# A two-layer decoder step on one core: the retention layer's values turned among the products, its rotation on GpSimd, its norms on ScalarE, its state updates spread over the head

## Chip, cores and metric

The kernel runs on one core of a Trainium2 chip. The metric is the device time of one execution in microseconds (us). TensorE (PE in the rows) multiplies matrices into PSUM, of which there are eight banks here; VectorE (DVE), ScalarE (ACT) and GpSimd (POOL) compute elementwise; SyncE (SP) issues DMAs, as ScalarE does too. All data are f32; each projection is made of three single-pass products of high and low parts.

## The reference

One inference step of two layers over a prompt of 512 tokens and a sample group of 8 x 8 tokens, 576 tokens (`T`) in all, width 2048. Layer 0 is differential attention and is not touched. Layer 1 is retention with 8 heads, keys 256 wide and values 512 wide. For each head:

```
q, k = rotate(h @ Wq, pos), rotate(h @ Wk, pos) / 16     # x1*cos - x2*sin | x1*sin + x2*cos
v, g = h @ Wv, h @ Wg                                    # 512 wide
# prompt: chunks of 128 tokens
scores = (q @ k.T) * decay
o      = scores @ v + (q @ state) * exp(log_g * (i + 1))
state  = exp(log_g * 128) * state + k_dec.T @ v
# sample: the same for 8 sequences of 8 tokens, each with a state of its own (256 x 512) that is read and returned
y      = x + rms_norm((head_rms_norm(o) * silu(g)) @ Wout)
```

## The kernel before

**A list of stages.** The host part of the program makes one list of stages (`plan`, L800). Every engine walks through this list and emits its own part of each stage, so the list is the order of work on every engine's queue. `c.before(name)` is the count of a semaphore at the end of all stages ahead of this one in the list, `c.done(name)` the count with it, `c.after(stage, name)` the count after a named stage. An engine that waits for `c.before(...)` therefore waits for all earlier stages that touch the semaphore, whichever of them the data need.

**Inputs of layer one.** The q, k, v and g of a head are six blocks of 256 columns (steps 0 to 5; the values are steps 2 and 3). The blocks of most heads are made by `Products`: for each block seven half-size products (`product`, 24 matmuls of 288 columns each) and sums. A product's weights are split into high and low parts by ScalarE and VectorE (`quad_split`), and each product but the third is drained by ScalarE (products 0 and 4, `half_act`) or by VectorE (`half_dve`) into `staged`. Two blocks alternate between the two halves of `staged` and the banks 0 to 2 and 3 to 5; banks 6 and 7 are free then. `mixed_store` (L1618) sends a finished block transposed (features by tokens) to DRAM, `retention_inputs`. Head 0's first four blocks and head 7's last four are made by plain projections (`in1`) before and after. Before the products, GpSimd makes four sums of 2304 elements (`x_rec`, L2365) for them.

**The heads.** `layer_one` (L614) is a list of 656 projection tiles, each of six matmuls of 288 columns: 128 for head 7's inputs (`FILL`), and then the output projection of layer one, 64 tiles (`PER_HEAD`) for each head's part. Four k-tiles are a weight chunk: eight tiles of the list. In the list's third tile of each chunk the next chunk is split (`split_w`: high part on ScalarE, L1534, low part on VectorE, L1849), and the chunk three ahead is loaded by SyncE (`load_w`, which waits for the splits before it). Output steps are drained by VectorE (`evacuate`, L1871) after the fifth and the eighth tile of eight; the bank that is drained at the fifth is needed again by the first tile of the next eight.

Between the tiles stand the stages of the heads, put there by `retention_work(h, stored)` (L560): `put(t, ...)` places a stage ahead of tile `64 h + BASE + t`, with `BASE` 8. Before the change a head goes like this (t in brackets). SyncE loads the values `rv4` (-40), q and k (-20), and the head's tables. VectorE rotates q and k (`rope`, -12 to -3): per tensor two operations of 576 elements and two of 1152. TensorE turns the values to rows (`natural` with "r", 0 to 9, 20 transposes in six groups, all through bank 7, each copied by ScalarE to `rvn`). Then `rs_keys` (13: the sample's scores, k turned, on VectorE also q with decay), `pad_rows` (14: 8 small DMAs that ScalarE issues, which spread the sample's rows over partitions), and `rs_mask` (22). The four chunks c follow at a distance of 9 tiles: `ret_scores` (15 + 9c: bank 4, drained by VectorE, and k turned in bank 5, drained by ScalarE with the decay), `ret_out` (18 + 9c: bank 6, copied and squared by ScalarE) and `ret_state` (19 + 9c: banks 4 and 5, VectorE). `silu_g` is at 24. At 48 come the mean squares (VectorE, then GpSimd's power), at 51 to 54 `ret_norm` on VectorE (L2195), one for each row tile of 128 tokens, and at 54, 57, 60, 63 `gate` (four transposes in bank 6 or 7, multiplied with silu(g) by VectorE, L2216) with its store three tiles later. The sample part is at 56: `rs_out` reads the eight states `Sin`; its norm is at 63, its gate at 67. The updates of the states `rs_state` are at 65, 69, 73 and 77: each is four matmuls in the banks 4 to 7 and four scaled additions by VectorE (L2203), and each waits for all four banks to be drained before. From 73 on ScalarE issues the stores of the eight states (`store_state`, 512 KB each), and 22 to 43 of the head before them their successors are loaded. Since a head lasts longer than 64 tiles, the end of one head (updates, stores) lies among the first stages of the next (its `natural`, `rs_keys`).

The functions that the diff touches, with what calls them:

## Time and profile before

| | us |
|---|---|
| median of 3 runs | 3679.14 (3670.4 to 3679.67) |
| the profiled execution | 3678.48 |
| its span, first to last instruction | 3675.8 |
| TensorE busy (matmuls) | 3404.7, 93% |
| VectorE / ScalarE / GpSimd busy | 2191.4 / 1093.5 / 100.1 |
| products of layer one | 1783 to 2673 |
| heads of layer one | 2673 to about 3640, then the last norm |
| mean granted clock of TensorE | 0.976 |

In the rows below, a stretch of the profile has for each engine the busy time and (x) the number of instructions. PEclk is the clock that TensorE was granted, as a share of full speed, 2.4 GHz; 0.5 is 1.2 GHz. In a row of the timeline the first number is the start, the second the time that the instructions of the row took together, and the bracket at the end says how long the engine stood idle before it and what released it. Matmuls overlap: the distance of two starts is the price of one, not its duration. A matmul of 512 f32 columns appears as two records.

### The profile page before, as it was taken

The page shows a single profiled execution, that of the slowest core. Times are in us where ns is not written, and L with a number is a line of the kernel's source. Part 1 is how long each engine was busy: PE and PEld are TensorE (multiplying, and loading weights), DVE is VectorE, ACT ScalarE, POOL GpSimd, SP SyncE. Part 2 cuts the span into 40 slices and gives each one's busy share as a digit, 9 for nine tenths or more (in the row PEclk, how much of TensorE's full clock was granted, in tenths as well). Part 3 has the DMA queues.
Part 4 walks back from the last instruction along what each step waited for, and adds up shares of the span by engine and source line. Part 5 has one row for each costly group of instructions (what it writes and reads, how often), then busy time and mean ns, then how long its engine had stood idle before and what let it go on. Part 6 is the DMA issues. An engine that isn't in the chain of part 4 may idle for free.

```text
span 3675.8 us, 65361 instructions
## 1 busy us (share of the span) xinstructions
PE 3404.7 (93%) x25284; PEld 3005.9 (82%) x25284; DVE 2191.4 (60%) x3311; ACT 1093.5 (30%) x1606; POOL 100.1 (3%) x91
## 2 busy tenths in 40 slices
PE   7999999999999998888999999999988888888897
PEld 7988887787788777687999999999976666666687
DVE  4466566656656665265677777677734445555565
ACT  4222222222222322133433333333322322222223
POOL 1000000000000000022000000000000000000000
PEclk9999999999999999999999999999999999999999
DMA  5466888788788877644233333333355545555444
GB/s 179 152 208 214 286 268 266 252 288 268 258 274 284 277 257 246 197 164 159 89 118 118 124 130 124 124 119 118 117 170 199 174 150 176 196 198 191 165 157 144
DMA packets 497126, 698.18 MB, mean 190 GB/s; under 512 B 37041, under 2 KB 295218, under 8 KB 493682
## 3 DMA queue, kind: packets, MB, share of 16 engines
q1 hardware_dynamic: 419010, 593.18, 49.4%
q10 hardware_dynamic: 77392, 100.55, 7.7%
q8 instruction: 201, 3.29, 0.4%
q0 software_dynamic: 416, 0.28, 0.1%
q14 instruction: 107, 0.88, 0.1%
HBM read 593.36 MB, written 98.96 MB: 188 GB/s over the span
## 4 chain that ended last, share of the span: by engine, by line
PE 80%; DVE 10%; issue 4%; DMA 3%; ACT 2%; SPq 1%; DVEq 0%; POOL 0%; ACTq 0%; POOLq 0%
PE low_banks L1230 53%; PE high_banks L1230 25%; PE high_banks L1233 3%; DVE WL L1849 2%; DVE area L2203 2%; DMA area<-in_cache_v 1%; ACT WH L1534 1%; SPq L1135 1%; DVE area L1945 1%; DVE x_rows L1871 1%; DMA WR<-in_w_in_ret 1%; ACT XH L1534 0%; ACT area L1591 0%; DVE area L2134 0%; DVE XL L1854 0%
## 5 line engine op out<-in xcount | busy, mean ns | idle before, releaser
L1230 PE MATMUL low_banks<-XH,WH 128*128 128x288 f32 (+2 forms) x4632 | 1143.3, 314 | 59.2 <-DVE WL L1849 32.1
L1230 PE MATMUL low_banks<-XH,WL 128*128 128x288 f32 (+2 forms) x4632 | 1075.6, 300 | 0.0
L1230 PE MATMUL low_banks<-XL,WH 128*128 128x288 f32 (+2 forms) x4632 | 1074.8, 300 | 0.0
L1230 PEld LDWEIGHTS low_banks<-XH,WH 128*128 128x128 f32 x4632 | 782.6, 193 | 195.6 <-issue 140.1
L1230 PEld LDWEIGHTS low_banks<-XL,WH 128*128 128x128 f32 x4632 | 785.7, 193 | 0.0
L1230 PEld LDWEIGHTS low_banks<-XH,WL 128*128 128x128 f32 x4632 | 785.3, 193 | 0.0
L1230 PE MATMUL high_banks<-area 128*32 128x256 f32 (+9 forms) x4720 | 637.7, 471 | 66.1 <-issue 14.1
L1230 PEld LDWEIGHTS high_banks<-area 128*32 128x32 f32 (+3 forms) x4720 | 273.7, 139 | 292.7 <-issue 212.7
L1849 DVE TENSOR_TENSOR WL<-WR,WH 128x1024 fp32r<-128x1024 f32 x273 | 347.2, 1272 | 272.1 <-ACT WH L1534 266.1
L1534 ACT ACTIVATE WH<-WR 128x1024 fp32r<-128x1024 f32 x273 | 288.2, 1056 | 483.8 <-PE low_banks L1230 401.0
L1945 DVE STREAM_TRANSPOSE area<-area 128x512 f32<-128x512 f32 x512 | 334.9, 691 | 113.2 <-PE high_banks L1230 64.9
L1534 ACT ACTIVATE area<-high_banks 128x512 f32<-128x512 f32 (+2 forms) x224 | 118.5, 535 | 845.9 <-PE high_banks L1233 585.1
L2085 DVE TENSOR_TENSOR WL<-area,WH 128x1024 fp32r<-128x1024 f32 x187 | 229.2, 1225 | 143.6 <-ACT WH L1534 141.4
L1534 ACT ACTIVATE WH<-area 128x1024 fp32r<-128x1024 f32 x188 | 199.9, 1063 | 258.3 <-DVE area L2079 151.1
L1233 PE MATMUL high_banks<-eye_sb,area 128*128 128x128 f32 (+2 forms) x984 | 163.7, 288 | 121.8 <-DVE area L2203 56.1
L1233 PEld LDWEIGHTS high_banks<-eye_sb,area 128*128 128x128 f32 (+2 forms) x984 | 120.8, 146 | 149.0 <-issue 109.8
L2079 DVE TENSOR_TENSOR area<-area 128x1024 f32<-128x1024 f32 x160 | 196.1, 1226 | 21.4 <-DVE third L2085 0.5
L1230 PE MATMUL high_banks<-mixes,WH 128*128 128x288 f32 x864 | 172.6, 294 | 0.0
L1230 PE MATMUL low_banks<-mixes,WH 128*128 128x288 f32 x848 | 169.4, 294 | 0.0
L2085 DVE TENSOR_TENSOR third<-area,third 128x1024 fp32r<-128x1024 f32 x93 | 114.0, 1226 | 88.0 <-ACT third L1534 87.1
L2319 POOL TENSOR_TENSOR area<-area,power 128x1 f32<-128x1 f32 (+4 forms) x67 | 52.8, 789 | 3524.0 <-DVE area L1820 3102.3
L1591 ACT ACTIVATE area<-low_banks 128x288 f32<-128x288 f32 (+2 forms) x192 | 78.9, 411 | 225.1 <-PE low_banks L1230 218.0
(178 smaller groups left out, 3184.4 us busy)
## 6 DMA issues: line engine op xcount, KB each, us to landing
area<-in_cache_k SPq DMA_DIRECT2D x512, 256.0 KB, 4.7
area<-in_cache_v SPq DMA_DIRECT2D x512, 256.0 KB, 5.3
area<-in_w_in_ret SPq DMA_DIRECT2D x161, 512.0 KB, 5.8
WR<-in_w_in_attn SPq DMA_DIRECT2D x136, 512.0 KB, 5.5
out<-area ACTq DMA_DIRECT2D x73, 512.0 KB, 3.9
WR<-in_w_out_ret SPq DMA_DIRECT2D x66, 512.0 KB, 3.9
area<-in_state_ret SPq DMA_DIRECT2D x64, 512.0 KB, 9.5
retention_inputs<-area ACTq DMA_DIRECT2D x48, 576.0 KB, 2.9
```

The costliest lines, as they stand in the source:

```text
L1135: sp.dma_start(Vr[t:128:GROUP, half * GROUP:(half + 1) * GROUP, :], cv[page, :, pair * 512:(pair + 1) * 512].rearrange("a (o j) n -> j (a ...
L1230: return nc.tensor.matmul(out, a, b, start=start, stop=stop, skip_group_check=True)
L1233: return nc.tensor.matmul(out, a, ident[0:n, 0:n], start=True, stop=True, is_transpose=True, skip_group_check=True)
L1534: return nc.scalar.activation(out, in_, ACT.Copy, scale=scale)
L1591: last = nc.scalar.activation(dst[:, lo:hi], bank[2 * cb + b][:, 0:hi - lo], f)
L1849: v.tensor_tensor(WL[:, slot, :, :], spare_chunk if spare else WR[:, slot, :, :], WH[:, slot, :, :].bitcast(f32), SUB).then_inc(sem["w_lo" ...
L1871: last = v.tensor_tensor(dst[:, lo:hi], bank[2 * cb + b][:, 0:hi - lo], dst[:, lo:hi], ADD)
L1945: v.transpose(KTs[:, :, 128 * (u % 2) + 32 * pp:128 * (u % 2) + 32 * pp + 32], Kr[:, slot, :].rearrange("p (m i) -> p m i", i=32)).then_in ...
L2079: v.tensor_tensor(to, a, b, op).then_inc(sem["quad_sums"], 1)
L2085: v.tensor_tensor(lo, quad(r, what), hi.bitcast(f32), SUB).then_inc(sem["w_lo"], 1)
L2203: v.scalar_tensor_tensor(out=mine, in0=mine, scalar=decay8[:, g:g + 1], in1=bank[4 + j][:, :], op0=MUL, op1=ADD).then_inc(sem[f"drained{4 ...
L2319: nc.gpsimd.tensor_tensor(out, a, power[0:R, 0:n], ALU.pow).then_inc(sem[name], 1)
```

## The change

The values are turned to rows when they are made: `turn_v` stands behind products 0, 1 and 2 of the following block (for head 0 among the projection before and the first products, for head 7 among its projection), through the banks 6 and 7, with a copy by ScalarE to `vstage`, and `store_v` sends rows of tokens to a new tensor `retention_values`. A head loads them ready (`load_rvn`). `natural` with "r" and the load of `rv4` are gone. The rotation moves to GpSimd, as five operations for each tensor (four of 576 elements, one of 1152). `ret_norm` moves to ScalarE. `BASE` is 16. In the head's list `rs_keys` is at 9, `pad_rows` at 10, `rs_out` at 21, an update at 24, 33, 42 and 50, the sample's norm at 30, its gate at 55, the other gates at 58 to 67. The state stores are issued by SyncE, even ones at 37 to 43, odd ones at 55 to 61, and the loads are at -12 to -3 and 4 to 13. `x_rec` stands at tile 104 in place of 40, its four parts in another order, and each `x_mix` waits for the part that it needs. The first two weight chunks behind the products go to spare places. The diff, cut to its core:

```diff
-BASE = 8
+BASE = 16
...
+        if n and self.pairs[n - 1][2] is not None:
+            h, hh = self.pairs[n - 1][2]
+            if i < 3:
+                out.append(Stage("turn_v", j=i, o=1 - n % 2))
+            if i == 3:
+                self.stores[mixed_row(h, 2 + hh)] = Stage("store_v", h=h, hh=hh)
+                out.append(self.stores[mixed_row(h, 2 + hh)])
+        elif i == 0 and n:
             out += self.store(n - 1)
...
+def turn_values(stores, h, hh, o, at):
+    stages = [Stage("turn_v", j=j, o=o) for j in range(3)] + [Stage("store_v", h=h, hh=hh)]
+    stores[mixed_row(h, 2 + hh)] = stages[3]
+    return {t: [x] for t, x in zip(at, stages)}
...
-        put(-40, loads["v"])
         put(-20, loads["q"], loads["k"])
+        put(-17, loads["v"])
         put(-14, Stage("load_head"))
         for k in range(8):
-            put(22 + 3 * k, Stage("load_state", b=2 * (k % 4) + k // 4))
+            put((-12, 4)[k // 4] + 3 * (k % 4), Stage("load_state", b=2 * (k % 4) + k // 4))
+    else:
+        put(-8, Stage("load_head"))
     for which in range(2):
-        for part in range(3):
-            put(-12 + (8 if h == 0 else 0) + 5 * which + 2 * part, Stage("rope", which=which, part=part))
-    for hh in range(2):
-        for j in range(3):
-            put(5 * hh + 2 * j, Stage("natural", what="r", hh=hh, j=j))
-    put(10, loads["g"])
-    put(24, Stage("silu_g"))
-    put(13, Stage("rs_keys"))
-    put(14, Stage("pad_rows"))
-    put(22, Stage("rs_mask"))
+        put(-13 + which, Stage("rope", which=which))
+    put(8, loads["g"])
+    put(22, Stage("silu_g"))
+    put(9, Stage("rs_keys"))
+    put(10, Stage("pad_rows"))
+    put(17, Stage("rs_mask"))
+    put(21, Stage("rs_out"))
+    put(27, Stage("ret_rstd", t=4, n=1))
+    put(30, Stage("ret_norm", t=4))
     for c in range(4):
-        put(15 + 9 * c, Stage("ret_scores", c=c))
+        put(14 + 9 * c, Stage("ret_scores", c=c))
         put(18 + 9 * c, Stage("ret_out", c=c))
         put(19 + 9 * c, Stage("ret_state", c=c))
-    put(49, Stage("store_state_p"))
+        put(24 + 9 * c - (c == 3), Stage("rs_state", g_=c // 2, e=c % 2))
+    for j in range(4):
+        put(37 + 2 * j, Stage("store_state", b=2 * j))
+        put(55 + 2 * j, Stage("store_state", b=2 * j + 1))
+    put(50, Stage("store_state_p"))
     put(48, Stage("ret_rstd", t=0, n=4))
+    put(55, Stage("gate", t=4))
+    put(58, Stage("store_ret", t=4))
     for t in range(4):
         put(51 + t, Stage("ret_norm", t=t))
-        put(54 + 3 * t, Stage("gate", t=t))
-        put(57 + 3 * t, Stage("store_ret", t=t))
-    put(56, Stage("rs_out"))
-    put(59, Stage("ret_rstd", t=4, n=1))
-    put(63, Stage("ret_norm", t=4))
-    put(67, Stage("gate", t=4))
-    put(70, Stage("store_ret", t=4))
-    for g in range(2):
-        for e in range(2):
-            put(65 + 4 * (2 * g + e), Stage("rs_state", g_=g, e=e))
-        for j in range(4):
-            put(73 + 8 * g + 2 * j, Stage("store_state", b=2 * j + g))
+        put(58 + 3 * t, Stage("gate", t=t))
+        put(61 + 3 * t, Stage("store_ret", t=t))
     kt = CH * (h % 2)
-    put(96 if h == 0 else 84, Stage("load_x", part=h % 2, kt=kt, row=CH * h, width=T, layer=1))
+    put(88 if h == 0 else 82, Stage("load_x", part=h % 2, kt=kt, row=CH * h, width=T, layer=1))
     for k in range(CH):
-        put(105 + 4 * k, Stage("split_x", part=h % 2, kt=kt + k, width=T))
+        put(97 + 4 * k, Stage("split_x", part=h % 2, kt=kt + k, width=T))
...
-    rec = lambda q, buf: [Stage("x_rec", q=q, buf=buf)]
+    recs = {buf: Stage("x_rec", q=q, buf=buf) for buf, q in ((3, (1, 1)), (1, (0, 1)), (2, (0, 0)), (4, (1, 0)))}
     at = {3: lambda: n.transpose(2), 4: lambda: n.square(3), 8: lambda: n.scale(3), 12: lambda: n.square(4), 20: lambda: n.transpose(3),
-          24: lambda: n.scale(4), 36: lambda: n.transpose(4), 40: lambda: rec((0, 0), 2) + rec((1, 0), 4) + rec((1, 1), 3) + rec((0, 1), 1),
+          24: lambda: n.scale(4), 36: lambda: n.transpose(4), 104: lambda: list(recs.values()),
...
+    turns = turn_values(proj.stores, 0, 0, 0, (164, 167, 170, 174))
     for t in range(6 * 32):
-        out += at[t]() if t in at else []
+        out += (at[t]() if t in at else []) + turns.get(t, [])
...
+    late = turn_values(proj.stores, 0, 1, 1, (0, 1, 2, 3))
+    prods.late_turn = [late[m][0] for m in range(4)]
...
-    begun = last.load(0), last.load(1)
-    begun[0][0].a["spare"] = begun[1][0].a["behind_products"] = True
-    opening = {9: [Stage("load_rope")], 4: begun[0], 2: begun[1]}
+    last.spares = {0: 0, 1: 1}
+    begun = [last.load(n) for n in range(3)]
+    begun[1][0].a["behind_products"] = begun[2][0].a["behind_products"] = True
+    opening = {9: [Stage("load_rope")], 4: begun[0] + begun[1], 2: begun[2]}
...
-    inputs[at:at] = [Stage("split_w", slot=1, spare=True)] + last.load(2)
-    inputs += [Stage("relay_area"), Stage("pads"), Stage("load_head")] + [Stage("load_state", b=2 * (k % 4) + k // 4) for k in range(8)]
+    inputs[at:at] = [Stage("split_w", slot=1, spare=0)]
+    inputs += [Stage("relay_area"), Stage("pads")] + [Stage("load_state", b=2 * (k % 4) + k // 4) for k in range(8)]
...
-            def load_v4(g, stored):
+            def load_rvn(g, stored):
                 wait_stored(stored)
-                sp.wait_ge(sem["w_used"], c.before("w_used"))
-                sp.wait_ge(sem["full7"], c.before("full7"))
-                row = mixed_row(g, 2)
-                sp.dma_start(rv4[:], mixed_d[row:row + 512, :].rearrange("(e p) t -> p e t", p=128)).then_inc(sem["v4_in"], 16)
+                for n in ("w_used", "full4", "full5", "full6", "padded_in"):
+                    sp.wait_ge(sem[n], c.before(n))
+                cols = slice(512 * g, 512 * g + 512)
+                sp.dma_start(rvn[:, 0:4, :], values_d[0:SEQ, cols].rearrange("(t p) n -> p t n", p=128)).then_inc(sem["rvn_in"], 16)
+                sp.dma_start(rvn[0:SMP, 4, :], values_d[SEQ:T, cols]).then_inc(sem["rvn_in"], 16)
...
+            def store_state(g, b):
+                for n in range(4, 8):
+                    sp.wait_ge(sem[f"drained{n}"], c.before(f"drained{n}"))
+                sp.dma_start(st_out[g + b * HEADS], Sin[:, b, :].rearrange("p (e v) -> p e v", e=2)).then_inc(sem[f"state_out{b}"], 16)
...
+            def turn_v(g, j, o):
+                for d in ("proj0_drained", "proj1_drained", "half_act", "half_dve"):
+                    pe.wait_ge(sem[d], c.before(d))
+                n = 6 + j % 2
+                free(n)
+                for t, R in TILES[2 * j:2 * j + 2]:
+                    for cb in range(2):
+                        at = (t % 2) * 256 + cb * 128
+                        last = tr(bank[n][0:R, at:at + 128], staged[:, 2 * o + cb, t * 128:t * 128 + R])
                 last.then_inc(sem[f"full{n}"], 1)
 
...
+            def turn_v(g, j, o):
+                n = 6 + j % 2
+                act.wait_ge(sem[f"full{n}"], c.done(f"full{n}"))
+                act.wait_ge(sem["vn_out"], c.before("vn_out"))
+                if j < 2:
+                    ins = copy(vstage[:, 2 * j:2 * j + 2, :], bank[n][:, :].rearrange("p (a b) -> p a b", a=2))
+                else:
+                    ins = copy(vstage[0:SMP, 4, :], bank[n][0:SMP, 0:256])
+                ins.then_inc(sem[f"drained{n}"], 1)
+
+            def store_v(g, h, hh):
+                for n in ("drained6", "drained7"):
+                    act.wait_ge(sem[n], c.before(n))
+                cols = slice(512 * h + 256 * hh, 512 * h + 256 * hh + 256)
+                act.dma_start(values_d[0:SEQ, cols].rearrange("(t p) n -> p t n", p=128), vstage[:, 0:4, :]).then_inc(sem["vn_out"], 16)
+                act.dma_start(values_d[SEQ:T, cols], vstage[0:SMP, 4, :]).then_inc(sem["vn_out"], 16)
 
...
+            def ret_norm(g, t):
+                act.wait_ge(sem["o_rstd"], c.before("o_rstd"))
+                copy(oN[:, t, :], oN[:, t, :], scale=rst[:, 5 + t:6 + t]).then_inc(sem["o_scaled"], 1)
...
-            def ret_norm(g, t):
-                dve.wait_ge(sem["o_rstd"], c.before("o_rstd"))
-                v.tensor_scalar(oN[:, t, :], oN[:, t, :], rst[:, 5 + t:6 + t], None, MUL).then_inc(sem["o_normed"], 1)
...
+            def rope_(g, which):
+                mine = (rqT, rkT)[which]
+                cos, sin = [rope[:, n * T:(n + 1) * T].rearrange("p (o t) -> p o t", o=1) for n in range(2)]
+                pool.wait_ge(sem["kz_ready"], c.before("kz_ready"))
+                pool.wait_ge(sem[f"qk_in{which}"], c.before(f"qk_in{which}"))
+                pool.wait_ge(rope_in, 16)
+                tt = nc.gpsimd.tensor_tensor
+                o.link(tt(rt[:, 0, :], mine[:, 1, :], sin[:, 0, :], MUL))
+                o.link(tt(rt[:, 1, :], mine[:, 0, :], sin[:, 0, :], MUL))
+                o.link(tt(mine[:], mine[:], cos.broadcast_to([128, 2, T]), MUL))
+                o.link(tt(mine[:, 0, :], mine[:, 0, :], rt[:, 0, :], SUB))
+                tt(mine[:, 1, :], mine[:, 1, :], rt[:, 1, :], ADD).then_inc(sem["rotated"], 1)
+                pool.wait_ge(sem["rotated"], c.done("rotated"))
```

## Rows read from the trace of the kernel before

**Rows 1.** Busy time by stage: stretch, length, engines, clock, DMA share, GB/s.

```profile
1783.00:2660.00 877.00, 877.00 (x6629) 877.00 (x6630) 620.84 (x630) 323.33 (x355) 0.00 (x0) 1.00 0.36 120
...
2705.00:3545.00 840.00, 714.27 (x4378) 572.25 (x4378) 428.18 (x673) 209.17 (x350) 22.48 (x16) 0.94 0.51 173
```

**Rows 2.** TensorE's waits, 2705 to 3545: total us, times, longest.

```profile
PE high_banks L1233 <- DVE area L2203: 56.1, 28, 3.3
```

**Rows 3.** Timeline of TensorE, one head, and a gate three heads later.

```profile
3081.46 0.76 PE L1233 MATMUL high_banks<-eye_sb,area 128*128 128x128 f32 x4 [3.56 <-DVE area L2195]
...
3114.99 0.63 PE L1233 MATMUL high_banks<-eye_sb,area 128*128 128x128 f32 x4 [2.98 <-DVE area L2203]
...
3132.01 0.42 PE L1230 MATMUL high_banks<-area 128*64 128x64 f32 x4 [1.01 <-DVE area L2203]
...
3132.74 0.50 PE L1230 MATMUL low_banks<-XH,WH 128*128 128x288 f32 x2
...
3140.22 1.10 PE L1230 MATMUL high_banks<-area 128*128 128x512 f32 x2 [1.24 <-issue]
...
3409.04 0.67 PE L1233 MATMUL high_banks<-eye_sb,area 128*128 128x128 f32 x4 [3.55 <-DVE area L2195]
```

**Rows 4.** Timeline of TensorE and VectorE: one state update.

```profile
3101.57 1.14 PE L1230 MATMUL high_banks<-area 32*128 32x512 f32 x8
...
3102.81 2.72 DVE L2203 SCALAR_TENSOR_TENSOR area<-area,high_banks 128x512 f32<-128x512 f32 x4 [1.59 <-PE high_banks L1230]
```

**Rows 5.** TensorE by stretch in the same head: length, busy, clock, DMA, GB/s.

```profile
3082.00:3086.00 4.00, 4.00 (x16) 0.59 0.00 0
...
3140.00:3177.00 37.00, 36.77 (x211) 1.00 0.78 279
```

**Rows 6.** Timeline of TensorE around a group of four transposes.

```profile
3093.49 0.60 PE L1233 MATMUL high_banks<-eye_sb,area 128*128 128x128 f32 x4
3093.84 0.51 PE L1230 MATMUL low_banks<-XH,WH 128*128 128x288 f32 x2
```

**Rows 7.** Timeline in the products: two products end and are drained.

```profile
1808.45 3.34 PE L1230 MATMUL high_banks<-mixes,third 128*128 128x288 f32 x24
1808.70 0.41 ACT L1534 ACTIVATE area<-low_banks 128x288 f32<-128x288 f32 x1 [2.09 <-PE low_banks L1230]
...
1811.63 0.43 PE L1230 MATMUL high_banks<-mixes,WH 128*128 128x288 f32 x2
...
1812.06 0.46 DVE L2096 TENSOR_TENSOR area<-high_banks,area 128x288 f32<-128x288 f32 x1
```

**Rows 8.** Timeline of ScalarE behind the DMA issues of `pad_rows`.

```profile
3139.65 0.47 ACT L1534 ACTIVATE area<-high_banks,area 128x256 f32<-128x256 f32 x1 [6.25 <-issue]
...
3142.57 1.05 ACT L1534 ACTIVATE WH<-WR 128x1024 fp32r<-128x1024 f32 x1
```

**Rows 9.** Timeline of VectorE: weight split, drain of an output step.

```profile
3143.72 1.23 DVE L1849 TENSOR_TENSOR WL<-WR,WH 128x1024 fp32r<-128x1024 f32 x1 [5.33 <-ACT WH L1534]
...
3146.19 0.94 DVE L1871 TENSOR_TENSOR x_rows<-low_banks,x_rows 128x288 f32<-128x288 f32 x2
```

**Rows 10.** Timeline of ScalarE: copy behind `rs_out`, and the silu.

```profile
3090.04 0.60 ACT L1534 ACTIVATE area<-high_banks 128x512 f32<-128x512 f32 x1 [12.96 <-PE high_banks L1230]
...
3147.84 2.13 ACT L1634 ACTIVATE area<-area 128x2304 f32<-128x2304 f32 x1 [4.22 <-PE low_banks L1230]
```

**Rows 11.** Timelines of GpSimd and VectorE, between the layers.

```profile
1639.74 4.55 POOL L2359 TENSOR_TENSOR area<-area 128x2048 f32<-128x2048 f32 x1
...
1672.97 23.30 POOL L2365 TENSOR_TENSOR area<-XH,XL 128x2304 f32<-128x2304 f32 x4 [11.46 <-DVE XL L2286]
...
1674.46 22.89 DVE L1849 TENSOR_TENSOR WL<-WR,WH 128x1024 fp32r<-128x1024 f32 x4 [1.56 <-ACT WH L1534]
```

**Rows 12.** Landing times: the states' loads (64), then q and k (16).

```profile
DMA to landing us min/median/max: 3.9/9.5/14.1
...
DMA to landing us min/median/max: 3.9/6.7/8.4
```

More of the change, by code:

```diff
@@ L109, in adds @@
         return {f"proj{a['cb']}_drained": 1, **({f"mixed_out{a['hh']}": 16} if a.get("row") is not None and a["cb"] and a["pieces"][-1][2] == T else {})}
+    if k == "turn_v":
+        return {f"full{6 + a['j'] % 2}": 1, f"drained{6 + a['j'] % 2}": 1}
     if k == "load_quads":
@@ L122, in adds @@
     if k == "rope":
-        return {"rotated": 1} if a["part"] == 2 else {}
+        return {"rotated": 1}
     if k == "load_x_tile":
@@ L549, in layer_one_inputs @@
     for m in range(prods.count):
-        out += (prods.split(m + 2) if m else []) + prods.product(m) + after.get(prods.count - m, [])
+        out += (prods.split(m + 2) if m else []) + prods.product(m) + (prods.late_turn[m:m + 1] if m < 4 else []) + after.get(prods.count - m, [])
     return out + prods.store(len(prods.pairs) - 1)
@@ L623, in layer_one @@
                norm_last(last))
+    for hh in range(2):
+        at = merge(at, turn_values(proj.stores, HEADS - 1, hh, hh, [32 * hh + t for t in (36, 39, 42, 46)]))
     out = []
@@ L765, in plan_projections @@
     for s, span in order:
-        proj.step("in1", column(0, s), rows, xs, span=span, after_sums=span is not None, kind="in1", hh=s % 2, row=mixed_row(0, s))
+        proj.step("in1", column(0, s), rows, xs, span=span, after_sums=span is not None, kind="in1", hh=s % 2, row=None if s in (2, 3) else mixed_row(0, s))
     return proj
@@ L780, in plan_last @@
     for s in range(2, 6):
-        proj.step("in1", column(HEADS - 1, s), list(range(0, KT, CH)), list(range(KT)), kind="in1", hh=s % 2, row=mixed_row(HEADS - 1, s))
+        proj.step("in1", column(HEADS - 1, s), list(range(0, KT, CH)), list(range(KT)), kind="in1", hh=s % 2, row=None if s in (2, 3) else mixed_row(HEADS - 1, s))
     for part in range(HEADS):
@@ L808, in plan @@
     todo = [(h, s) for h in range(HEADS) for s in range(6)][4:-4]
-    prods = Products([(column(h, s), mixed_row(h, s)) for h, s in todo], {})
+    prods = Products([(column(h, s), mixed_row(h, s), (h, s - 2) if s in (2, 3) else None) for h, s in todo], {})
     segs.append(Segment(norm_between(proj, prods)))
@@ L1519, in x_tr @@
                     last.then_inc(sem["xt_full"], 1)
-            run(pe, c, dict(project=project, product=lambda bank, **a: product(bank_=bank, **a), products_end=products_end, scores=scores, p_transpose=p_transpose, pv=pv, o_transpose=o_transpose,
+            run(pe, c, dict(project=project, product=lambda bank, **a: product(bank_=bank, **a), products_end=products_end, turn_v=turn_v, scores=scores, p_transpose=p_transpose, pv=pv, o_transpose=o_transpose,
                                   natural=natural, place_q=place_q, qk=qk, soft_new=soft_new, e_transpose=e_transpose, e_new=e_new_, mix=mix,
@@ L1748, in store_state_p @@
                 act.dma_start(sp_out[g], Sp[:]).then_inc(sem["sp_out"], 16)
-            def store_state(g, b):
-                for n in range(4, 8):
-                    act.wait_ge(sem[f"drained{n}"], c.before(f"drained{n}"))
-                act.dma_start(st_out[g + b * HEADS], Sin[:, b, :].rearrange("p (e v) -> p e v", e=2)).then_inc(sem[f"state_out{b}"], 16)
             def store_ret(g, t):
@@ L2105, in product_drain, with x_mix @@
                 dve.wait_ge(sem["half_dve"], c.done("half_dve"))
-            def x_mix(g, to, half):
-                dve.wait_ge(sem["x_recs"], c.before("x_recs"))
+            def x_mix(g, to, half, rec):
+                dve.wait_ge(sem["x_recs"], c.after(rec, "x_recs"))
                 t1, t2, t3, t4 = [mix_raw[i][:, 4 * half:4 * half + 4, :] for i in (1, 2, 3, 4)]
```

120 lines of the change are left out of this document (53 added, 67 removed).

## The prediction

> **What bounds the kernel now.** I read the busy times of all engines by stage first [rows 1]. TensorE is the bound nearly everywhere. While the products of layer one run it is busy all the time, at full clock and with 0.36 of the DMA engines' time used: whatever is put among the products costs its full price. In the stretch of the heads it is busy 714 of 840 us and its mean granted clock is 0.94. There is the slack that a new order can win.
>
> It stands idle for 840 - 714.3 = 125.7 us there [rows 1]; the waits of TensorE say for what, with 56.1 us in 28 waits for one line of VectorE, the state update, at the head [rows 2]. The timeline of one head shows each of them [rows 3]. First comes the gate, which waits for the norms on VectorE (3.56 us). Then the transposes of the values wait, once for a gate's drain (2.4, row not shown) and three times for the state update `rs_state` just before (L2203: 1.98, and twice 2.98, of which one is shown), since the transposes (`natural`) wait for bank 7, the last that an update drains. Its four scaled additions take 2.72 us [rows 4], and the next transposes come one tile later. Then `rs_keys` and `ret_scores` wait (1.01 and about the same), and the first `ret_out` (1.24). Together some 17 us of a head; a head takes (3409.04 - 3081.46) / 3 = 109.2 us [rows 3].
>
> The clock comes on top. After the waits of 3.56, 1.98, 2.98 and 2.98 us the granted clock falls: 0.59 over 4 us behind the first, so 1.2 GHz for (1 - 0.59) / 0.5 x 4 = 3.3 us of them, and the same comes behind the waits of 1.98 and 2.98 us. A mean of 0.94 over 840 us is 840 x 0.06 / 0.5 = 100 us at 1.2 GHz, some 30 such drops, four a head. They cost at most half their length, 50 us; as TensorE isn't always at work in them I take 45, 1.5 us each. The waits of 1.0 to 1.24 us are followed by no drop: the clock is 1.00, 2.4 GHz, over the 37 us behind them [rows 5].
>
> **What goes.** In `retention_work` an update now stands between the chunks, and no transposes follow it; the norms go to ScalarE, and the gate stands three places after the last of them. So the named waits go: -126 us, and with them up to -45 us of clock. The transposes of the values leave the heads, 20 for each. Four of them push the projection matmuls back by 3093.84 - 3093.49 = 0.35 us, and the next pair is 0.08 slower, 0.43 [rows 6]; two about 0.26. A half head is 0.43 + 0.43 + 0.26 = 1.12 us, a head 2.3. Seven heads leave this stretch (the last one's stay): -16 us. In all 187 us can be won in layer one. What is left of a head is 109.2 - 17 - 6 - 2.3 = 84 us.
>
> **What comes among the products.** There `turn_v` stands behind `product` and its `product_drain`, and waits for `half_act` and `half_dve` as counted before it. That includes the drain of the product just issued. TensorE, which now starts the next product without a pause, must wait. For the first turn: the next product starts at 1808.45, the ScalarE copy of product 0 ends at 1808.70 + 0.41 = 1809.11, so about 0.7 us. For the second: next product 1811.63, VectorE's addition ends 1812.06 + 0.46 = 1812.52, so 0.9 us [rows 7]. The third has no drain before it. With the transposes: 0.7 + 0.9 + 1.1 and 0.1 to restart is 2.8 us for each column block of values, 12 of them (heads 1 to 6): +34 us. Head 0's two: one among the tiles of the projection before (1.1), one among the first products (2.8): +4. I price these waits fully; they are as short as those that no drop followed [rows 3, 5]. Sum +38 us.
>
> **New waits in a head.** I follow ScalarE's queue. `pad_rows` issues 8 small DMAs there. Before, it stands four positions ahead of the weight split. Now it is at position 26 of the 64, in the list directly ahead of `split_w` of that position, with `rs_keys` one before. From the start of `rs_keys` (3132.01) to the first ScalarE work behind the issues (3139.65) is 7.6 us [rows 3, 8]. Then the high part of the weights 1.05 [rows 8], VectorE's low part 1.23 [rows 9], and 0.1 of handing over: 10.0 us. Behind this split on VectorE stands the drain of the step (`evacuate`, 0.95 [rows 9]), and tile 32 needs both: 11.0 us. TensorE gets there after `rs_keys` (3132.74 - 3132.01, 0.8 with its slow first pair [rows 3]), seven tiles of 6 matmuls at (1811.63 - 1808.45) / 24 = 0.1325 [rows 7], and scores, as large as `rs_keys`, 0.7: 7.1 us. A wait of 3.9 us, which is long enough for one drop (1.5): 5.4 us a head, 43 us for eight. It is a wait that the order before does not have.
>
> Second: `rs_out` now stands before silu and `ret_scores` of chunk 1, and an update waits right behind for bank 5. The squares start some 0.3 us after `rs_out` and take 1.3 us (two passes like the one shown, 0.6 each, and a reading), the silu 2.13, the copy with decay 0.47 [rows 8, 10]: 4.3 us with a hand-over, where TensorE needs three tiles and the scores, 3.05. 1.25 us a head, 10 in all, no drop.
>
> Third, small ones: the two later updates stand one tile (0.8) behind the scores, whose copy takes 0.47 and two hand-overs: 0.3 each.
>
> The rotation goes to GpSimd. The trace before has no such operation there; the nearest rows are 2048 elements in 4.55 us and 2304 in 5.8 (23.30 / 4) [rows 11], 2.2 and 2.5 ns an element. Per tensor 4 x 576 + 1152 elements = 3456: 7.7 to 8.7 us, both 15.4 to 17.4, and 1 us of links. I take 17. Nothing would be gained below the first; contiguous rows like the first argue for the lower end, short ones for the upper. The cover: q lands about when the last update begins (SyncE passes the state stores, which wait for the drains of the update before it, 1.24 + 2.72 = 4.0 us from its start [rows 4], and q takes 6.7 us at the median [rows 12]); from there TensorE has 22 tiles (17.6), the update (1.1) and five gates (2.2), 21 us. But VectorE and GpSimd hold one another up: four weight splits that take 1.23 us alone took 22.89 us beside the 23.30 us of `x_rec` [rows 11], each as long as the GpSimd operation beside it. Three splits fall in the rotation, +3.7 us for GpSimd. 17 + 3.7 = 20.7 against 21: covered just so; I put 0.5 us a head. A split waits for at most 2.9 us (1152 elements); it has some 4 us before its tile. If the cover were gone, the price is what exceeds 21 us, per head.
>
> The Trainium skill (SBUF — State Buffer, section "Who interferes with whom") says the same of both inputs in SBUF and adds that whoever starts first blocks the other for the whole instruction. By it either order of start must be reckoned with, which changes no term above; the slower rival below is where it would show.
>
> SyncE: the 8 state stores (0.4 us each to issue) wait in its queue for updates and gates. Behind them are the weight loads, which are issued three chunks ahead, some 22 tiles or 17 us before use, and take no longer than the states; then q and k; the state loads. The last state load stands behind the late split; 6.6 us are left before `rs_out`, against 3.9 at best and 9.5 at the median before [rows 12], where eight went together. I put 0.3 us. Small waits: 0.6 + 0.5 + 0.3 = 1.4 a head, 11 in all. For the first head the weight chunk behind 4 MB of states stays the limit, now without the transposes to fill the time: +4. Stores cost nothing on ScalarE, which had idle time anyway. The bytes stay; 173 GB/s x 109.2 us [rows 1] in 92 us are 205 GB/s, below the 279 of one window here [rows 5]. `x_rec` stands later in the list, but GpSimd reaches it by the same semaphores: 0.
>
> **Sum.** Layer one: -187 + 43 + 10 + 11 + 4 = -119 us (one head about 92 for 109). Products +38. Together -81 us. The profiled execution took 3678.5 us (span 3675.8), the median of the runs is 3679.1: 3597 us, and 3598 by the median.
>
> **Rivals.** *A, the new waits stay away*: the DMA issues overlap better and the drains come sooner; without the 43 and half of the waits among the products (10): 3544 us, most of 3520 to 3558. Against it: the queue orders above are plain. 0.12.
>
> *B, half the gain is eaten*: state loads land at 9.5 us or more (3 us a head), the rotation ends 3 us late, and each brings a clock drop (1.5): 8 x 7 = 56 us more, 3653 us (3636 to 3668). For it: more bytes per us, and a cover of nearly nothing. 0.18.
>
> *C, the waits only move*: each update still holds up the next thing on TensorE, as now (3.0 us x 3 and the drops), (9 + 4) x 6 to 8 = 78 to 104 us back: 3675 to 3701. Against it: an update's own matmuls (1.07) and three tiles, 3.5 us, now cover its third drain at 1.24 + 3 x 0.68 = 3.3 [rows 4]. 0.04.
>
> *D, slower through GpSimd*: the rotation takes the time that the lock lets it, the split and the rotation waiting for each other in turn. It decides from 10 us a head (81 / 8), that is a rotation of 31 us instead of 21; with 15 us late, 3597 + 8 x 15 = 3717. For it the row of 22.89 us, where VectorE lost 22.89 - 4 x 1.23 = 18 us; against it only three splits in the window, and shorter operations. 0.06.
>
> The forecast has 0.60; its own range is 3562 to 3635. The 80% range reaches into A and B: 3545 to 3655. A difference under 0.3% (11 us) can't be told from no change. Faster 0.60 + 0.12 + 0.18 = 0.90 and a little of C: 0.91; within 0.3%: 0.02 of C; slower: 0.07.
>
> **What would show it.** The distance from gate to gate should be 90 to 94 us. Waits for L2203 and the norms gone; one wait of about 4 us for the weight split eight tiles behind `rs_keys`, with a clock window of 0.6 behind it; TensorE busy 877 of some 910 us in the products, two gaps of 0.7 to 0.9 at every block of values; ten GpSimd operations of 1.3 to 2.9 us a head that end before `rs_keys`. Wrong would be: `rs_keys` waiting for GpSimd, `rs_out` for a DMA, a mean clock still at 0.94.

## The result, and the profile after

The changed kernel takes 3648.2 us (median of five runs, 3639.3 to 3649.8) against 3679.7 us before (3670.4 to 3685.2): 0.991 of it, interval 0.989 to 0.993. That is 31 us less; the prediction was 3597 us, 81 less. The profiled execution has a span of 3647.2 us. Busy time by stage (stretch, length, then as in [rows 1]):

```profile
1783.00:2712.00 929.00, 909.01 (x6843) 903.10 (x6843) 624.70 (x635) 343.23 (x397) 0.00 (x0) 1.00 0.35 117
2745.00:3525.00 780.00, 696.49 (x4302) 554.85 (x4303) 375.64 (x591) 216.87 (x356) 136.00 (x87) 0.95 0.57 193
```

The products now end at 2713.17 us where they ended at 2672.29, both having begun at 1783: +41. What follows them up to the last norm takes 905.0 us, before 974.5: -69.5, where -119 was forecast. TensorE is idle for 780 - 696.5 = 84 us of the heads. Its clock is 0.95 in the mean, so 78 us are still at 1.2 GHz. Its waits, and then VectorE's, 2745 to 3525 (total, times, longest):

```profile
PE low_banks L1260 <- DVE x_rows L1921: 31.2, 18, 3.7
PE high_banks L1263 <- DVE area L2248: 21.6, 7, 7.0
PE high_banks L1263 <- ACT area L1573: 13.5, 8, 2.5
```

```profile
DVE area L2248 <- DMA gated_retention<-area: 99.5, 17, 10.4
```

The wait for the state update that led [rows 2] is gone. In its place TensorE waits for drains of the output steps (L1921) and of the gate (L2248), and VectorE stands in that gate for 99.5 us, until a gated tile on its way out has landed. One head shows how. TensorE, with the gates of this head and one of the next:

```profile
3014.93 0.66 PE L1263 MATMUL high_banks<-eye_sb,area 128*128 128x128 f32 x4 [1.68 <-ACT area L1573]
...
3026.25 1.09 PE L1263 MATMUL high_banks<-eye_sb,area 128*128 128x128 f32 x4 [2.56 <-DVE area L2248]
3028.84 0.82 PE L1260 MATMUL low_banks<-XH,WH 128*128 128x288 f32 x2 [1.51 <-DVE x_rows L1921]
...
3038.69 0.50 PE L1260 MATMUL low_banks<-XH,WH 128*128 128x288 f32 x2 [1.02 <-DVE x_rows L1921]
...
3050.18 0.82 PE L1260 MATMUL low_banks<-XH,WH 128*128 128x288 f32 x2 [3.52 <-DVE x_rows L1921]
...
3112.84 0.66 PE L1263 MATMUL high_banks<-eye_sb,area 128*128 128x128 f32 x4 [1.66 <-ACT area L1573]
```

VectorE and ScalarE's queue in the same 25 us:

```profile
3016.12 0.42 DVE L2248 TENSOR_TENSOR area<-high_banks,area 128x256 f32<-128x256 f32 x1
...
3025.41 0.69 DVE L2248 TENSOR_TENSOR area<-high_banks,area 128x512 f32<-128x512 f32 x1 [8.01 <-DMA gated_retention<-area]
...
3036.99 0.69 DVE L2248 TENSOR_TENSOR area<-high_banks,area 128x512 f32<-128x512 f32 x1 [4.70 <-DMA gated_retention<-area]
```

```profile
3016.64 0.46 ACTq L1808 DMA_DIRECT2D gated_retention<-area  x1
```

The samples' gate (3016.12) writes buffer 0 of `gt`, its store is issued at 3016.64, and the next gate, of tile 0, writes buffer 0 too (`t % 2`). It waits 8 us for that store. Before, the samples' gate was the last of a head, with nothing close behind it. The issues of the gated stores, 2745 to 3480 (count, size, median us to landing), first of the kernel before and then of this one:

```profile
gated_retention<-area ACTq DMA_DIRECT2D x28, 256.0 KB, 2.3
```

```profile
gated_retention<-area ACTq DMA_DIRECT2D x28, 256.0 KB, 7.4
...
gated_retention<-area ACTq DMA_DIRECT2D x7, 128.0 KB, 8.7
```

And the DMA engines in the gates' time (length, TensorE busy, clock, DMA share, GB/s), before and after:

```profile
3081.00:3095.00 14.00, 13.54 (x91) 0.88 0.13 39
```

```profile
3015.00:3043.00 28.00, 22.91 (x155) 0.88 0.90 312
```

In the order before, the gates had the DMA engines nearly to themselves. Now the four odd states of a head are stored and four of the next loaded between places 52 and 61, around the gates (from 55): 0.90 of the engines' time and 312 GB/s, where the mean of the heads is 193. From the first state update of head 1 to that of head 7 (2874.45, 3461.90) a head takes 97.9 us; the gates of the two heads shown are 3112.84 - 3014.93 = 97.9 apart. The forecast had 92.

### The profile page after: what moved, and what is told of

Read it like the earlier page. It is cut to its first block, busy times and chain, and to the rows that moved or that the text cites. A ratio compares the mean times of both kernels' runs of the same rounds, so it can differ in the third digit from the quotient of the medians.

```text
span 3647.2 us, 65439 instructions
## 1 busy us (share of the span) xinstructions
PE 3399.0 (93%) x25284; PEld 2996.4 (82%) x25284; DVE 2123.6 (58%) x3207; ACT 1115.9 (31%) x1646; POOL 232.5 (6%) x171
## 4 chain that ended last, share of the span: by engine, by line
PE 78%; DVE 7%; DMA 5%; issue 3%; ACT 3%; SPq 1%; ACTq 1%; POOL 1%; DVEq 0%; POOLq 0%
PE low_banks L1260 51%; PE high_banks L1260 25%; DMA gated_retention<-area 3%; DVE WL L1899 2%; PE high_banks L1263 2%; DMA area<-in_cache_v 1%; ACT WH L1573 1%; DVE x_rows L1921 1%; DVE area L1995 1%; SPq L1159 1%; ACTq L1776 0%; ACT area L1573 0%; ACTq L1775 0%; DMA WR<-in_w_in_ret 0%; DMA area<-in_cache_k 0%
## 5 line engine op out<-in xcount | busy, mean ns | idle before, releaser
L1260 PE MATMUL high_banks<-area 128*32 128x256 f32 (+8 forms) x4720 | 633.5, 468 | 41.5 <-DMA area<-in_cache_v 14.4
L1899 DVE TENSOR_TENSOR WL<-WR,WH 128x1024 fp32r<-128x1024 f32 x272 | 363.1, 1335 | 226.7 <-ACT WH L1573 220.6
L1260 PEld LDWEIGHTS high_banks<-area 128*32 128x32 f32 (+2 forms) x4720 | 273.9, 139 | 256.8 <-issue 186.1
L2351 POOL TENSOR_TENSOR area<-area,power 128x1 f32<-128x1 f32 (+3 forms) x67 | 43.2, 646 | 2320.3 <-DVE area L1870 1772.9
```

Of the source, the lines that this page charges most:

```text
L1260: return nc.tensor.matmul(out, a, b, start=start, stop=stop, skip_group_check=True)
L1899: v.tensor_tensor(WL[:, slot, :, :], WR[:, slot, :, :] if spare is None else spare_chunk[spare], WH[:, slot, :, :].bitcast(f32), SUB).then ...
L2351: nc.gpsimd.tensor_tensor(out, a, power[0:R, 0:n], ALU.pow).then_inc(sem[name], 1)
```

## The experiments

Theory T: the missing 50 us are VectorE's waits in the gate, with two causes, the order of the gates on two buffers and the states' traffic that makes a store land late. Rivals: GpSimd's hold on VectorE (G), SyncE's queue (S), the padding, the norms. Each kernel is the changed one with the edit shown; ratios are to the kernel before, "a head" is measured from the state updates of heads 1 and 7 as above.

**Three buffers for the gated tiles** (the third fits once `kn_s` has moved).

```diff
-        return {"gt_out%d" % (a["t"] % 2): 16}
+        return {"gt_out%d" % gt_buf(a["t"]): 16}
+def gt_buf(t):
+    return (t + 1) % 5 % 3
```

> The changed kernel (3648.2 us, 0.9909 of before) with three buffers in place of two for the gated tiles on their way out: each gate then follows the store that last used its buffer by six places of the order (about 9 us) or more, where now it is three. Theory T (VectorE is held in the gate by the landing of gated stores, 99.5 us in seventeen waits over eight heads' time, and TensorE then waits for its drains, 31 + 22 us, and loses its clock): those waits go almost whole, a head falls from 98.6 us to 91 to 93, and the kernel to 3590 to 3610 us, ratio 0.976 to 0.981. Rival G (GpSimd's rotation and late weight splits hold VectorE, the gate's wait only shows time that would be lost anyway): ratio stays 0.989 to 0.991. Rival Q (stores land late because all DMA queues are full of state traffic, and the wait only moves to the next user of the data): at most 10 us gained, 0.988.

Measured: 3601.7 us, 0.979 (0.977 to 0.981); a head 90.5 us. As T has it. The time and the head are nearly the prediction's own, 3597 and 92; in part by luck, since its padding term was too large by about what it had left out elsewhere (see the sum below). VectorE's waits for gated stores, 2745 to 3480, in this kernel (waiter, us, times), and the stores' issues with their median landing:

```profile
  DVE area L2253: 10.1, 8
```

```profile
gated_retention<-area ACTq DMA_DIRECT2D x32, 256.0 KB, 7.8
```

The stores land as late as in the changed kernel; VectorE hardly stands waiting for them.

**The samples' gate early.**

```diff
-    put(55, Stage("gate", t=4))
-    put(58, Stage("store_ret", t=4))
+    put(39, Stage("gate", t=4))
+    put(42, Stage("store_ret", t=4))
```

> The changed kernel with the samples' gate and its store moved from places 55 and 58 of the head to 39 and 42, nothing else. T: of the two held gates of a head one goes (the gate of tile 0, which waits for the samples' store three places ahead), and with it TensorE's wait for the last norm (1.7 us a head); the waits of tiles 2 and 3 for the stores of tiles 0 and 1 stay. A head falls by 3.5 to 5 us, the kernel to 3608 to 3622 us, ratio 0.980 to 0.984. Rival G: only the norm's 1.7 us a head goes, 3635 us, 0.987 to 0.988. If the sum of waits in the gates stays at 99 us because the third and fourth gates wait longer, T's account of which store holds what is wrong.

Measured: 3603.2 us, 0.980 (0.978 to 0.981); a head 91.7. Somewhat more than expected, and without a byte of memory. VectorE's waits for gated stores fall from 99.5 to 45.8 us (2745 to 3525), and TensorE's wait for the last norm (13.5 us in the changed kernel's trace) is gone.

**The state stores issued by ScalarE again** (`store_state` from the block of SyncE to that of ScalarE).

> The changed kernel with the sample states' stores issued by ScalarE again, at the same places. T: the 2 MB of stores and 2 MB of loads still fall between the gates, so gated stores still land in 7 to 9 us and the time stays within 10 us of the changed kernel's, 3643 to 3658 us (0.990 to 0.994); they may land later still, being behind state stores in one queue. Rival S (it is the stores in SyncE's queue, ahead of loads and weights, that cost the time): 3600 to 3620 us, 0.979 to 0.984. The prediction priced this part of the change at nothing.

Measured: 3657.0 us, 0.994 (0.993 to 0.996). Rival S falls. Issuing them on SyncE is even worth some 13 us (0.9944 against 0.9909), where the prediction had nothing. The gated stores' median landing stays at 7.4 us for the 256 KB ones: which queue issues the states doesn't matter to that. VectorE's waits for them still rise, from 92.7 to 108.6 us (2745 to 3480); why, no run shows.

**The rotation on VectorE again** (the three parts of the kernel before, at places -12 + 5 `which` + 2 `part`).

> The changed kernel with the rotation on VectorE again, in six parts a head, ahead of the keys' transposes. T: VectorE takes 8 to 10 us more a head where it is busy 0.71 of the time, and TensorE waits for some of it: 0 to 3 us a head, the kernel 3648 to 3672 us (0.991 to 0.998). Rival G (GpSimd's work beside VectorE slows VectorE's): the 3 us or so that the lock costs a head come back, 3610 to 3630 us (0.981 to 0.987).

Measured: 3638.1 us, 0.989 (0.988 to 0.991), not to be told from the changed kernel. In this order the rotation's move to GpSimd gives nothing: VectorE's 49 us more of work, 2745 to 3480, come out of its waits (51 us for gated stores there, in place of 92.7). Since VectorE's own work rises as GpSimd's goes, this run doesn't price GpSimd's hold by itself; but the 3610 to 3630 us that G asked for did not come, and 44 us came back in the run with three buffers, with the rotation still on GpSimd. G falls as the cause of the missing 50 us.

**The first four state loads early.**

```diff
-            put((-12, 4)[k // 4] + 3 * (k % 4), Stage("load_state", ...))
+            put((-24, 4)[k // 4] + 3 * (k % 4), Stage("load_state", ...))
```

> The changed kernel (0.9909 of before) with the loads of the next head's first four states at the head's places 40, 43, 46 and 49 in place of 52, 55, 58 and 61, so that 2 of the 4 MB of states that move among the gates are gone from there. T with its second half (the gated stores land in 7 to 9 us in place of 2 because the states' traffic shares the DMA engines): the gates' waits for stores fall from 99 us to 30 to 65 us, the kernel to 3612 to 3632 us, 0.982 to 0.987. If only the order of the two buffers counts and the traffic doesn't, the stores land as late as now and the time stays, 0.989 to 0.992.

Measured: 3630.3 us, 0.9885 (0.987 to 0.990): less than expected, and the interval overlaps the changed kernel's. VectorE's waits for gated stores fell only from 92.7 to 71.7 us (2745 to 3480), the median landing of the 256 KB stores to 5.5. Alone it decides nothing; the run without the states (below) does.

**The turnings ahead of the drains.** In `Products.product` the three `turn_v` are appended before the `product_drain` of the product just issued.

> The changed kernel with each turning of values among the products put ahead of the drain of the product just issued, where now it stands behind it and waits for that drain. The products' stretch is 41.1 us longer than before, 13 blocks of 3.16 us, of which 0.71 and 0.81 us a block are waits ahead of the turnings. If these are waits for the drains, as the order of the stages says, 13 x 1.5 = 20 us go: 3624 to 3634 us, 0.985 to 0.988. Rival: they are the pipeline's cost of changing from products to transposes, and stay: 3645 to 3650 us.

Measured: 3623.6 us, 0.985 (0.984 to 0.987). The products, which begin at 1786.99 in this execution and at 1782.78 in the changed kernel's, end at 2692.86: 905.9 us in place of 930.4, 24.5 less or 1.9 for each of 13 blocks. The gaps were waits for the drains; the second block of values in the changed kernel, then the same turnings in this one:

```profile
1902.64 0.63 PE L1263 MATMUL high_banks<-eye_sb,area 128*128 128x128 f32 x4 [0.71 <-issue]
...
1907.25 0.63 PE L1263 MATMUL high_banks<-eye_sb,area 128*128 128x128 f32 x4 [0.81 <-DVE area L2146]
```

```profile
1904.45 0.60 PE L1263 MATMUL high_banks<-eye_sb,area 128*128 128x128 f32 x4
...
1908.07 0.60 PE L1263 MATMUL high_banks<-eye_sb,area 128*128 128x128 f32 x4
```

**The norms on VectorE again**, at the same places. (ScalarE also waits for them now ahead of its copies in `ret_out` and `rs_out`, which write the same rows; TensorE's waits for ScalarE don't grow by it.)

> The changed kernel with the five norms of a head on VectorE again, at the same places. If ScalarE's slower norms are what TensorE's 1.7 us a head ahead of the samples' gate cost, up to 13 us come back, 3635 to 3648 us; T says that VectorE, held in the gate just behind, takes the norms before it is held and loses nothing by them. Against it: VectorE gets 3 us more a head. I expect 0.987 to 0.991.

Measured: 3672.2 us, 0.999 (0.998 to 1.000): 29 us slower than the changed kernel, a miss for T's sentence about them. TensorE now waits 56.4 us in seven waits for the norms ahead of the samples' gate:

```profile
3029.02 1.12 PE L1263 MATMUL high_banks<-eye_sb,area 128*128 128x128 f32 x4 [8.21 <-DVE area L2229]
```

```profile
3019.86 2.95 DVE L1897 TENSOR_TENSOR WL<-WR,WH 128x1024 fp32r<-128x1024 f32 x1 [0.40 <-ACT WH L1573]
3022.84 3.04 DVE L2229 TENSOR_SCALAR area<-area 128x512 f32<-128x512 f32 x2
3025.80 0.93 DVE L1919 TENSOR_TENSOR x_rows<-low_banks,x_rows 128x288 f32<-128x288 f32 x2
3026.77 2.19 DVE L2229 TENSOR_SCALAR area<-area 128x512 f32<-128x512 f32 x2
```

The norms stand behind a state update and a weight split that GpSimd's rotation stretches from 1.22 to 2.95 us, and the samples' gate stands one place behind them. In this order the norms' move carries nearly the whole gain of the change.

**The combined version**: three buffers (now `t % 3`), samples' gate early, turnings first, and `pad_rows` at place 11 in place of 10, behind the weight split.

> Three gate buffers (3601.7 us alone), the samples' gate at place 39 (3603.2 alone), the turnings ahead of the drains, and the padding's DMA issues one place later, behind the weight split that waits for them. By T the first two remove the same waits for the most part: together 3590 to 3600; the turnings give 20 us and the padding 5 to 10: 3560 to 3578 us, 0.968 to 0.973.

Measured: 3567.7 us, 0.970 (0.969 to 0.972); a head 90.1. Hardly a gate waits for a store now, and two other waits show at every head, TensorE's ahead of `rs_out` and VectorE's ahead of the mask:

```profile
3110.99 1.09 PE L1265 MATMUL high_banks<-area 64*128 64x512 f32 x2 [3.11 <-issue]
```

```profile
3106.97 0.74 DVE L2206 TENSOR_SCALAR area<-area 128x256 f32<-128x256 f32 x2 [4.65 <-DMA area<-area]
```

For the first the profile names nothing. `rs_out` waits for the last of the head's eight state loads, which SyncE issues at 3098.22; it lands 12.7 us later, at 3110.9, and TensorE goes on at 3110.99.

**The same with the state loads sooner** and the mask later.

```diff
-            put((-12, 4)[k // 4] + 3 * (k % 4), Stage("load_state", ...))
+            put((-12 + 3 * k, 2 * k - 9)[k // 4], Stage("load_state", ...))
-    put(17, Stage("rs_mask"))
+    put(20, Stage("rs_mask"))
```

> The combined version (0.9703 of before) with the last four state loads of a head at the places -1, 1, 3 and 5 in place of 4, 7, 10 and 13, and the mask of the padded keys at place 20 in place of 17. The combined version's trace shows two waits that the faster head has laid bare: TensorE waits 1.9 to 4.2 us a head ahead of the samples' output for the last state load, and VectorE 5.6 us a head ahead of the mask for the padded rows. If both lie on the path, a head falls by 3 to 4 us and the kernel by 20 to 30 us, to 0.963 to 0.965 (3540 to 3548 us). If the loads only land late because the DMA engines are full, moving their issue moves nothing: 0.969 to 0.971.

Measured: 3531.7 us, 0.962 (0.960 to 0.963), the best of all: 144 us under the kernel before as it was measured beside it (3675.6), and more than expected. Both waits are gone; what each of the two edits gave isn't told apart. A head takes 84.8 us; the prediction's floor, without any wait, was 84. The heads' stretch, 2745 to 3480:

```profile
2745.00:3480.00 735.00, 711.00 (x4666) 582.73 (x4667) 413.59 (x642) 233.76 (x370) 148.68 (x86) 1.00 0.63 216
```

With a single wait of over 2 us there (2.15) the mean clock is 1.00.

**The same again, rotation on VectorE.**

> The same as the run above, but the rotation on VectorE again, in six parts a head. Alone, put back into the changed kernel, it gave 0.9892 against 0.9909: VectorE was held anyway. Where VectorE isn't held any more, its further 9 us a head (0.72 busy becomes 0.8) should cost: 5 to 25 us more than the run above, 0.965 to 0.971. If GpSimd's lock of VectorE costs as much as the work it takes off, the two are the same within 0.1 of a per cent.

Measured: 3546.3 us, 0.966 (0.965 to 0.968); a head 87.4. What was worth nothing in the changed kernel is worth 17 us here.

**The padding later, alone.**

```diff
-    put(10, Stage("pad_rows"))
+    put(11, Stage("pad_rows"))
```

> The changed kernel (0.9909) with the padding's eight DMA issues on ScalarE one place later, behind the weight split. The prediction priced this at 5.4 us a head, 43 us in all (3.9 us of wait and the clock's drop behind it). If so: 3602 to 3610 us, 0.979 to 0.981. The changed kernel's trace has only 1.2 us of wait there, ahead of tile 32's matmuls; by it 5 to 12 us come back: 0.9875 to 0.9895. If later padding makes the mask's wait for the padded rows hold VectorE instead, nothing is gained or some us are lost, 0.990 to 0.993.

Measured: 3624.6 us, 0.987 (0.985 to 0.989), about 14 us by the ratios (27 by the two profiled spans); a head 93.8. A little more than the second expectation and far less than the first: TensorE's waits for L1921 fall from 31.2 to 13.4 us (2745 to 3480). The mask's wait for the padded rows appears, 38.2 us of VectorE, and takes little.

**No state traffic at the gates**: the early loads, and the stores of the four odd states left out, so that half of the samples' states are never written.

> The changed kernel with no state traffic among the gates: the first four state loads of a head at places 40 to 49 as in the run with early loads, and the stores of the four states with odd numbers left out altogether, so that half of the samples' states never reach the output. Early loads alone took the gates' waits for stores from 93 to 72 us and the stores' median landing from 7.4 to 5.5 us, with 0.9885. T's second half (the traffic makes the stores land late): the gated stores land in 2 to 3.5 us and the gates' waits fall under 20 us, the kernel to 3595 to 3612 us, 0.978 to 0.982. If the stores land late for another reason (their 512-byte rows, the weights' loads, the stores of one queue one behind the other), landing stays above 5 us and the ratio above 0.985.

Measured: 3604.7 us, 0.981 (0.980 to 0.983); a head 90.6. Waits for gated stores, and their issues:

```profile
  DVE area L2251: 37.5, 11
```

```profile
gated_retention<-area ACTq DMA_DIRECT2D x32, 256.0 KB, 3.1
```

So T's second half holds in the main. The landing and the time came as expected, the waits did not: they fell from 92.7 to 37.5 us, where under 20 were expected. With the two buffers and their order as they are, taking the traffic away gives back some 35 us (0.9909 to 0.981). What of it is the left-out stores' own issue and bytes isn't told apart.

## Why the prediction was wrong

**The products were right.** +38 us forecast, +41.1 measured: 13 blocks of 3.16 us where the working had 2.8, with the two gaps of 0.7 and 0.9 found as 0.71 and 0.81. The turnings-first run shows that they are what the prediction called them, and where the 3 us over come from: without the drains 1.3 us are left of a block, about the 1.2 of the working, so the drains cost 1.9 and not 1.6.

**The state updates were right.** No wait for the update's drains is left beyond 0.55 us, once; rival C has gone. The update behind the scores of chunk 1 waits 0.8 us (2.1 in the first head), against 1.25.

**The step that failed** is the paragraph on SyncE, in the sentences "The bytes stay; [...] in 92 us are 205 GB/s, below the 279 of one window here", with the sum's silence about who waits for `gt_out`. The measured 3648 us lies outside the forecast's 3562 to 3635. The bytes stayed (193 GB/s in the mean), but their place didn't: the change puts 4 MB of states a head around the gates, 0.90 of the DMA engines' time, and a mean over a head can't show that. The same change moves the samples' gate from last to first, onto the buffer that tile 0 needs next. Both together turned a store that nobody waited for into 99.5 us of VectorE, which drains TensorE's outputs. Priced at nothing, it measured 44 us (0.9909 to 0.979 of 3679), shown by the third buffer: with it the kernel takes 3601.7 us.

**The padding** had the right place and too large a size. Behind its DMA issues TensorE waits at tile 32: 1.2, 1.9, 2.0, 3.5, 1.2, 3.7, 3.5 and 2.8 us, 19.8 in all (31 were forecast, 3.9 each, and 12 of clock). Three things made it smaller. From the start of `rs_keys` (3140.66) to the weight split on ScalarE it is 6.9 us where the working had 7.6 to the same place in ScalarE's queue; the row that it was read from also held the issue of a state store (3139.14 there), which the new order has on SyncE.

```profile
3142.41 0.53 ACTq L1775 DMA_DIRECT2D area<-area  x1
...
3146.82 0.61 ACTq L1776 DMA_DIRECT2D area<-area  x1
3147.53 1.06 ACT L1573 ACTIVATE WH<-WR 128x1024 fp32r<-128x1024 f32 x1 [5.15 <-issue]
```

In the first three heads tile 32 waits for the split alone and not for a drain behind it (0.95 us). And in the head shown TensorE came late itself: after its wait of 2.42 us it ran at 1.2 GHz and took 9.1 us from `rs_keys` to the wait, where the working had 7.1.

```profile
3138.95 0.82 PE L1260 MATMUL low_banks<-XH,WH 128*128 128x288 f32 x2 [2.42 <-DVE x_rows L1921]
...
3150.97 0.51 PE L1260 MATMUL low_banks<-XH,WH 128*128 128x288 f32 x2 [1.20 <-DVE x_rows L1921]
```

```profile
3139.00:3145.00 6.00, 6.00 (x26) 0.50 1.03 373
```

Nor did each wait bring a clock drop: over the 4 us behind the eight, in order, the granted clock was 1.00, 0.66, 1.00, 0.62, 1.00, 0.50, 1.00 and 0.63, four drops for the forecast's eight.

**The gate "three places after the last" norm** holds for tile 0 and not for the samples' gate, which stands one place behind it: 1.7 us a head, 13.5 in all, not in the sum.

**The rotation** was priced about right: it ran from 3106.82 to 3125.06, 18.2 us for the 20.7 of the working, and ended 15 us ahead of `rs_keys` (3140.66), since the late gates gave it time. Rival B's amount came nearly true (3653 us), by luck: its mechanism did not happen, and its own terms, two times (3 + 1.5) a head, are 9 and not 7, 72 us and not 56; in the combined version, though, the last state load does come late (3.1 us), as B said. In the changed kernel `rs_keys` waits for GpSimd once, 0.9 us in the first head, in the best version twice, 0.3 and 0.9 us. Rivals A and D did not happen.

**The sum again**: 3597, + 44 for the gates' stores, + 13 for the norm, - 29 to - 16 for the padding (14 to 27 of 43), + 3 for the products: 3628 to 3641. Some 7 to 20 us are left. Each ratio here is uncertain by some 6 us, so little of that is certain, and no run places it. The longest wait of TensorE, 7.0 us for a gate's drain at the end of the first head, is not in it: with three buffers it is 0.97 us, so it is among the 44.

## What to carry to other kernels

A mean of GB/s over a stage says nothing about a transfer in it: ask, for every store whose buffer is written again, how many places lie between its issue and the next writer, and what else is in the DMA engines in those places. When a stage changes its place in a hand-written order, go through the buffers that it shares with its new neighbours, not only through the queues. And price the parts of a change once more when the largest wait is gone: the rotation's move was worth nothing before, and 17 us after.

## What was not expected of the hardware

- A store of 256 KB that landed in 2.3 us (median) took 7.4 in the changed kernel and 7.8 with three buffers, in stretches where the DMA share was 0.90 and 0.96 (3010 to 3037); with less state traffic it took 3.1. The Trainium skill (DMA: Bandwidth & Descriptors, "Queues, rings and completion order") says that each DMA engine takes turns between the queues that have work, a packet at a time. The run with all state stores on ScalarE's own queue, behind which a gated store would have to wait its turn, had the same 7.4 us; no run here tells a turn between queues from one within a queue.
- VectorE and GpSimd held each other up in both directions, as the Trainium skill (SBUF — State Buffer, "Who interferes with whom") has it for a VectorE operation with two inputs in SBUF: a weight split of 1.23 us took 3.35 beside the rotation, and the rotation's next operation 2.28 in place of 1.43.

```profile
3110.23 3.35 DVE L1899 TENSOR_TENSOR WL<-WR,WH 128x1024 fp32r<-128x1024 f32 x1 [0.39 <-ACT WH L1573]
```

```profile
3109.84 2.65 POOL L2408 TENSOR_TENSOR area<-area 128x1152 f32<-128x1152 f32 x1
3112.57 2.28 POOL L2409 TENSOR_TENSOR area<-area 128x576 f32<-128x576 f32 x1
3114.93 1.42 POOL L2410 TENSOR_TENSOR area<-area 128x576 f32<-128x576 f32 x1
```

- The clock fell behind a wait of 3.52 us (0.62 over the next 4 us) and not behind one of 1.20 (1.00), as in [rows 5]; but not behind one of 3.54 us either (1.00), and it did behind one of 1.85 (0.66). The length of the wait alone does not tell; the prediction went by it.

```profile
3050.20:3054.20 4.00, 4.00 (x15) 0.62 1.01 334
3348.60:3352.60 4.00, 4.00 (x22) 1.00 0.96 322
```
